# A hybrid attention and retention layer on eight cores: later loads, latents kept in SBUF, one table load

**Profiler page.** How to read it: one execution, slowest core, us unless ns; L and a number is a source line. 1 busy time by engine, 2 the same in 40 slices (tenths; PEclk the granted TensorE clock), 3 DMA queues, 4 the chain that set the end, 5 groups by cost and what they waited for, 6 DMA issues and landing times.

```text
span 2053.8 us, 34093 instructions; the slowest of 8 cores (2042.5 to 2053.8 us)
## 1 busy us (share of the span) xinstructions
PE 1919.5 (93%) x9942; PEld 898.2 (44%) x10080; DVE 878.7 (43%) x1789; ACT 1036.9 (50%) x2076; POOL 658.4 (32%) x967
## 2 busy tenths in 40 slices
PE   1789999879999999999988999999999999999998
PEld 1455555434334444443444444444444444444443
DVE  3566777674333545567666523122121313131121
ACT  4555756559999999887785212121211212121111
POOL 2455666442222424355334423030302111020202
PEclk9999999989999999999999999999999999999999
DMA  9766864351001323333437764040211313040101
GB/s 297 238 138 128 202 168 133 113 158 56 34 13 57 91 57 106 88 101 113 132 113 155 185 150 148 1 134 11 90 54 62 82 45 100 11 134 11 62 6 47
DMA packets 112395, 206.52 MB, mean 101 GB/s; under 512 B 59096, under 2 KB 62168, under 8 KB 107992
## 3 DMA queue, kind: packets, MB, share of 16 engines
q1 hardware_dynamic: 108472, 178.65, 27.9%
q0 software_dynamic: 3744, 25.69, 7.8%
HBM read 166.55 MB, written 48.76 MB: 105 GB/s over the span
## 4 chain that ended last, share of the span: by engine, by line
PE 82%; DMA 5%; SPq 3%; issue 3%; ACT 3%; DVE 2%; POOL 1%; POOLq 0%; DVEq 0%; ACTq 0%
PE bank L611 81%; SPq L581 3%; ACT PT L587 1%; PE bank L618 1%; DMA w1f<-w 1%; DMA Wd<-wd 1%; DMA wstage<-wout 1%; DMA yg_scr<-yn 1%; DMA Wu<-wu 1%; DVE PT L590 0%; SPq L584 0%; DMA ckTb<-ck_scr 0%; DMA kpb<-kp_scr 0%; ACT Np L587 0%; POOL bag L590 0%
## 5 line engine op out<-in xcount | busy, mean ns | idle before, releaser
L587 ACT ACTIVATE PT<-bank 128x512 bf16<-128x512 f32 (+1 forms) x1088 | 555.2, 587 | 53.1 <-PE bank L611 48.9
L611 PE MATMUL bank<-Q,KT 96*128 96x512 bf16 (+3 forms) x1152 | 402.3, 364 | 5.7 <-ACT PT L587 2.9
L611 PE MATMUL bank<-PT,V 128*128 128x512 bf16 (+3 forms) x1114 | 381.1, 361 | 16.9 <-DVE PT L590 7.6
L611 PE MATMUL bank<-h2T,Wg 128*128 128x512 bf16 x1408 | 333.5, 379 | 2.5 <-DVE bag L1292 1.5
L587 ACT ACTIVATE sgt<-bank 128x512 bf16<-128x512 f32 x176 | 104.9, 596 | 457.1 <-PE bank L611 438.6
L611 PE MATMUL bank<-h2T,Wu 128*128 128x512 bf16 x1408 | 332.1, 379 | 2.4 <-DVE mixt L598 1.4
L611 PE MATMUL bank<-Wd,h1T 128*128 128x512 bf16 x1376 | 303.0, 379 | 5.5 <-DMA Wd<-wd 3.8
L590 DVE TENSOR_TENSOR h1T<-bank,sgt 128x512 bf16<-128x512 f32 x176 | 121.5, 691 | 379.5 <-PE bank L611 365.1
L611 PE MATMUL bank<-W,hT 128*128 128x512 bf16 (+2 forms) x1263 | 258.9, 358 | 20.1 <-ACT W L587 7.3
L611 PEld LDWEIGHTS bank<-Wd,h1T 128*128 128x128 bf16 x1408 | 137.6, 98 | 170.3 <-issue 5.0
L611 PEld LDWEIGHTS bank<-PT,V 128*128 128x128 bf16 x1152 | 109.8, 97 | 233.4 <-issue 196.0
(11 more groups left out here) (165 smaller groups left out, 2102.7 us busy)
## 6 DMA issues: line engine op xcount, KB each, us to landing
xt<-x SPq DMA_DIRECT2D x64, 512.0 KB, 4.8
x_scr<-xt SPq DMA_DIRECT2D x32, 512.0 KB, 2.6
xa<-x_scr SPq DMA_DIRECT2D x32, 512.0 KB, 3.6
xb<-x_scr SPq DMA_DIRECT2D x32, 512.0 KB
out<-xb SPq DMA_DIRECT2D x32, 512.0 KB
waf<-w_ada SPq DMA_DIRECT2D x4, 2048.0 KB
wadab<-w_ada POOLq DMA_DIRECT2D x8, 1024.0 KB, 10.8
yg_scr<-yn SPq DMA_DIRECT2D x32, 256.0 KB, 9.0
```

The costliest lines, as they stand in the source:

```text
L587: return OP("act", lambda g: g.activation(out=out, in_=in_, func=func, **kw), r, w)
L611: x = g.matmul(out, lhsT=l, rhs=rh, start=st, stop=sp, **kw)
```

**Timings so far.**

- time, three runs: 2063.44 us median (2057.67 to 2324.44)
- profiled execution: 2055.5 us, span of the slowest core 2053.8 us
- spans of the eight cores: 2042.5 to 2053.8 us
- mean granted clock: 0.985 to 0.989
- TensorE, matmul: 1919.5 us busy, 93% of the span
- ScalarE, VectorE, GpSimd: 1036.9, 878.7 and 658.4 us busy
- chain that ended last: TensorE 82%, DMA 5%, sync queue 3%, issue 3%
- moved in the first slices of 51 us: 297, 238, 138, 128, 202 GB/s

**Reference program.**

```python
mod = silu(c) @ w_ada + b_ada
sh1, sc1, g1, sh2, sc2, g2 = split(mod, 6)
h = rmsnorm(x, pre_norm_mix) * (1.0 + sc1) + sh1
z = h @ w_in
cq, ckv, kpe, rq, rk, rv, rg = split(z)          # 384, 256, 32, 256, 256, 512, 512 columns
y_mla = rmsnorm(mla_group(cq, ckv, kpe, ...), mla_out_norm)   # causal, 8 heads, latent q and kv
y_ret = retention_group(rq, rk, rv, rg, ...)                  # 4 heads, chunks of 128
x = x + g1 * rmsnorm(concat(y_mla, y_ret) @ w_out, post_norm_mix)
h = rmsnorm(x, pre_norm_ffn) * (1.0 + sc2) + sh2
x = x + g2 * rmsnorm((silu(h @ w_gate) * (h @ w_up)) @ w_down, post_norm_ffn)
```

**Patch.** Loads that follow a set point: the second block's x, two constants of the mixing part and the table stores now wait for a given operation (casts of the second chunk of modulation weights; a late matmul). The output projection's weights are loaded one eighth at a time between the score matmuls of the first attention block, where before they were loaded together at the second. The later modulation weights are loaded one chunk per block, behind the scaling that follows the transposes of the next block, and the last chunk is used in the last block. The last block's latents are used from the buffers in which they are made, without the scratch tensors. The sine table is laid out so that one transfer loads it, in place of four. The transposes of the second block are recorded between the steps of the first. The search for a placement of buffers takes another start argument.

```diff
@@ -307,8 +307,8 @@
 
-    def place(self, times=None):
-        for seed in range(200):
+    def place(self, times=None, first=0):
+        for seed in range(first, first + 200):
             plan = self._place(seed, times)
@@ -656,11 +657,15 @@
 
+    scaled_by = [None]
+
     def load_x(sb):
...
             xt = S.buf("xt", D)
-            dma("sp", xt.v, dr["x"][(sb * 4 + j) * 128:(sb * 4 + j + 1) * 128, :], w=[xt])
+            x = dma("sp", xt.v, dr["x"][(sb * 4 + j) * 128:(sb * 4 + j + 1) * 128, :], w=[xt])
+            if sb == 1:
+                x.deps.update(held)
             lst.append(xt)
@@ -682,7 +687,10 @@
 
+        part = [-1]
+
         def scaled():
+            part[0] += 1
             if sb == 0:
@@ -694,7 +702,7 @@
             if sb == 1:
-                for c in range(8):
+                for c in range(2 * part[0], 2 * part[0] + 2):
                     if c % 2 == 0:
@@ -705,7 +713,7 @@
                 v = bcast(hT.v[:, c * 128:c * 128 + 1], [[D, 4], [1, 128]])
-                ts("dve", v, v, a1.v[:, c:c + 1], ALU.mult, sh1.v[:, c:c + 1], ALU.add, [(hT, j) for j in range(4)] + [a1, sh1], [(hT, (0, c))])
+                scaled_by[0] = ts("dve", v, v, a1.v[:, c:c + 1], ALU.mult, sh1.v[:, c:c + 1], ALU.add, [(hT, j) for j in range(4)] + [a1, sh1], [(hT, (0, c))])
         return hT, stats, scaled
@@ -802,17 +810,22 @@
 
-        def spread():
+        def spread(after):
 
             for k, t_ in enumerate((fC, fN, fS)):
-                dma("sp", bass.AP(dr["tab"].tensor, k * 128 * 512, [[512, 128], [1, 512]]), t_.v, r=[t_], w=[(tabD, k)])
+                where = [[512, 128], [1, 512]] if k == 0 else [[32 * 512, 8], [512, 16], [1, 512]]
+                x = dma("sp", bass.AP(dr["tab"].tensor, 128 * 512 + (k - 1) * 16 * 512 if k else 0, where), t_.v, r=[t_], w=[(tabD, k)])
+                x.deps.add(after)
         return Ct, St, tabD, spread
...
 
+    held = []
     for ch in range(4):
...
         for q in range(4):
-            cp(("dve", "act", "dve", "pool")[q], wb.v[:, q * 1024:(q + 1) * 1024], wa[ch].v[:, q * 1024:(q + 1) * 1024], [wa[ch]], [(wb, q)])
+            x = cp(("dve", "act", "dve", "pool")[q], wb.v[:, q * 1024:(q + 1) * 1024], wa[ch].v[:, q * 1024:(q + 1) * 1024], [wa[ch]], [(wb, q)])
+            if ch == 1:
+                held.append(x)
         lst = []
@@ -864,25 +877,30 @@
 
+    late = [None]
+
     def zmm(hT, j, gi, bk):
         a, n = groups[gi]
-        mm([(PS[bk][:, 0:n], hT.v[:, j * D + c * 128:j * D + (c + 1) * 128], W1v[gi][:, c, :], c == 0, c == 7, {}) for c in range(8)],
+        late[0] = mm([(PS[bk][:, 0:n], hT.v[:, j * D + c * 128:j * D + (c + 1) * 128], W1v[gi][:, c, :], c == 0, c == 7, {}) for c in range(8)],
            [hT, W1[gi]], [PSB[bk]])
...
     Wvf = S.buf("Wvf", 2 * 512)
-    dma("sp", Wvf.v.rearrange("p (c n) -> p c n", c=2), dr["wkv"][:, 512:1024].rearrange("(c p) n -> p c n", p=128), w=[Wvf])
+    x = dma("sp", Wvf.v.rearrange("p (c n) -> p c n", c=2), dr["wkv"][:, 512:1024].rearrange("(c p) n -> p c n", p=128), w=[Wvf])
+    x.deps.update(held)
     for c in range(2):
...
            [Wvf, smallc], [(Wv, c)])
-    dma("sp", Dm.v, dr["dmask"], w=[Dm])
+    x = dma("sp", Dm.v, dr["dmask"], w=[Dm])
+    x.deps.update(held)
     dma("sp", wk.v, dr["wkc"], w=[wk])
...
 
-    def ada_load(ch):
+    def ada_load(ch, after=()):
         wb = adab[ch] = adar()
-        dma("pool", wb.v, dr["w_ada"][ch], w=[wb])
+        x = dma("pool", wb.v, dr["w_ada"][ch], w=[wb])
+        x.deps.update(after)
 
@@ -1007,7 +1025,7 @@
         cp("dve", kpT.v[0:32, j * 128:(j + 1) * 128], PSbf[bk][0:32, 384:512], [PSB[bk]], [(kpT, j)])
-        if j == 3:
+        if j == 3 and sb < NSB - 1:
             dma("sp", dr["ckT"][sb], ckT.v, r=[ckT], w=[(ckD, sb)])
@@ -1098,8 +1117,11 @@
         def a():
-            ck = rg["ckTb"]()
-            dma("sp", ck.v, dr["ckT"][t], r=[(ckD, t)], w=[ck])
+            if t == NSB - 1:
+                ck = RS[t]["ckT"]
+            else:
+                ck = rg["ckTb"]()
+                dma("sp", ck.v, dr["ckT"][t], r=[(ckD, t)], w=[ck])
             for pair in pairs:
@@ -1115,14 +1137,16 @@
         def load():
-            box["cq"] = S.buf("cqTb", 1536, BF16)
-            dma("sp", box["cq"].v, dr["cqT"][s], r=[(cqD, s)], w=[box["cq"]])
+            if s == NSB - 1:
+                box["cq"] = RS[s]["cqT"]
+            else:
+                box["cq"] = S.buf("cqTb", 1536, BF16)
+                dma("sp", box["cq"].v, dr["cqT"][s], r=[(cqD, s)], w=[box["cq"]])
             box["C"] = S.buf("Cq", 512)
...
             dma("sp", box["C"].v, bass.AP(tab, s * 16 * 512, [[0, 8], [512, 16], [1, 512]]), r=[tabD], w=[box["C"]])
-            for hd in range(4):
-                dma("sp", box["S"].v[hd * 32:(hd + 1) * 32, :], bass.AP(tab, (128 + s * 16) * 512, [[128 * 512, 2], [512, 16], [1, 512]]), r=[tabD], w=[(box["S"], hd)])
+            dma("sp", box["S"].v, bass.AP(tab, (128 + s * 32) * 512, [[0, 4], [512, 32], [1, 512]]), r=[tabD], w=[box["S"]])
 
@@ -1158,9 +1182,12 @@
 
-        kp = S.buf("kpb", 512, BF16)
-        dma("sp", kp.v[64:96, :], dr["kpT"][:, t * 512:(t + 1) * 512], r=[(kpD, t)], w=[kp])
-        cp("act" if t % 3 == 2 and e == 0 else "dve", KT[t][e].v[64:96, :].rearrange("p (h n) -> p h n", h=4), bcast(kp.v[64:96, :], [[0, 4], [1, 512]]),
+        if t == NSB - 1:
+            kp, lo = RS[t]["kpT"], 0
+        else:
+            kp, lo = S.buf("kpb", 512, BF16), 64
+            dma("sp", kp.v[64:96, :], dr["kpT"][:, t * 512:(t + 1) * 512], r=[(kpD, t)], w=[kp])
+        cp("act" if t % 3 == 2 and e == 0 else "dve", KT[t][e].v[64:96, :].rearrange("p (h n) -> p h n", h=4), bcast(kp.v[lo:lo + 32, :], [[0, 4], [1, 512]]),
            [kp], [(KT[t][e], "pe")])
@@ -1185,8 +1211,6 @@
         R = RS[sb]
-        if 0 < sb < NSB - 1:
-            ada_load(ada_list[sb])
         if sb + 1 < NSB:
@@ -1194,11 +1218,13 @@
                     if part == 3:
+                        scale_h()
                         follow(j)
...
                     ada_load(ada_list[0])
-                xst(part)
-            scale_h()
+                if part < 2:
+                    xst(2 * part)
+                    xst(2 * part + 1)
         if sb == NSB - 1:
@@ -1210,6 +1236,8 @@
                 kstart(j)
+                if j == 0:
+                    ada_chunk(ada_list[sb])
             latents(sb, R, 3)
@@ -1223,23 +1251,21 @@
                 scale_h()
+                ada_load(ada_list[sb + 1], scaled_by)
             z_part(sb, hT, R, j)
...
                 xst(2 * j + 1)
-            if j == 1 and sb < NSB - 1:
+            if j == 1:
                 ada_chunk(ada_list[sb])
-                if sb == 2:
-                    ada_load(ada_list[NSB - 1])
-            if j == 3 and sb == 2:
-                ada_chunk(ada_list[NSB - 1])
         if sb == 0:
             ada_chunk(ada_list[sb])
+            ada_load(ada_list[1])
         if sb == 5:
...
         if sb == 1:
-            spread()
+            spread(late[0])
         hT = hT2
@@ -1310,11 +1336,14 @@
 
-    def load_wo():
-        for c in range(8):
+    last = {}
+
+    def load_wo(c):
+        if True:
             for hf in range(2):
                 f = S.buf("wstage", 512)
-                dma("sp", f.v, dr["wout"][c * 128:(c + 1) * 128, hf * 512:(hf + 1) * 512], w=[f])
+                x = dma("sp", f.v, dr["wout"][c * 128:(c + 1) * 128, hf * 512:(hf + 1) * 512], w=[f])
+                x.deps.add(last["s"])
                 ts("pool", Wo[c // 2].v[:, c % 2 * D + hf * 512:c % 2 * D + (hf + 1) * 512], f.v, ogh.v[:, c:c + 1], ALU.mult, 0.0, ALU.add, [f, ogh], [(Wo[c // 2], (c, hf))])
@@ -1418,10 +1447,9 @@
             fill += ql
+            fill = merge(fill, [_freeze(lambda: load_wo(c)) for c in range(8)])
             dens = 1.3
         else:
-            if si == 1:
-                load_wo()
             fill += (ql if si + 1 < NSB else []) + outproj(order[si - 1], yms[si - 1])
@@ -1449,7 +1477,7 @@
             for o, kb, c0 in parts:
-                mm([(PS[bk][:, o:o + 512 - c0], KT[t][h // 4].v[0:96, h % 4 * 512 + (kb % 4) * 128:h % 4 * 512 + (kb % 4 + 1) * 128],
+                last["s"] = mm([(PS[bk][:, o:o + 512 - c0], KT[t][h // 4].v[0:96, h % 4 * 512 + (kb % 4) * 128:h % 4 * 512 + (kb % 4 + 1) * 128],
                      Qcur.v[0:96, h * 512 + c0:(h + 1) * 512], True, True, {})],
@@ -1609,14 +1637,14 @@
         plan, best = S0.place(), None
-        for _ in range(ROUNDS):
+        for k in range(ROUNDS):
             S = Sched(plan)
...
                 best = (S.model_time, plan)
-            plan = S0.place(S.times()) or best[1]
+            plan = S0.place(S.times(), SEED * (k + 1)) or best[1]
         S = Sched(best[1])
```

More of the change, by code:

```diff
@@ L562 @@
 ROUNDS = 4
+SEED = 0
 def bcast(v, dims):
@@ L1092, in record @@
     fbank = zbank
+    RS = [{} for _ in range(NSB)]
     def one_by_one(lst, r, w):
@@ L1174, in record @@
```

(1 more changed line is left out.)

**Forecast.** The prediction took TensorE, mostly its matmuls, to bound the kernel, with gains only where it idles or runs slow early. Terms of 5, 4 and 10 us sum to 19 us off about 2059: 2040 us, range 2020 to 2058.

**Effect.** Change in run time: -0.87%.

The changed kernel takes 2044.0 us (median; the lowest of its runs 2041.45), the kernel before 2063.44 us. The ratio is 0.9913, with a 95% interval of 0.9895 to 0.9931: about 18 us faster.

A forecast was written before the change was run, and what follows sets the result against it.

The forecast's parts named there:

- start-up: Input projection's weights, waited for 27.71 us: holding back the second block's 2 MB of x clears their way, 5 us gained.
- the last block's latents: End of the first part: using them from SBUF removes a 5.17 us landing for keys and queries, 4 us gained.
- the first attention block: Output-projection weights' loads precede an 8.05 us latents' load; spreading them behind score matmuls wins 10 of 17 us lost.
- The way to a slower kernel that was named: Held x arrives behind all weights, block 1's transposes wait about 27.71 us more: about 2087 us; chance 0.03 slower by over 2%.
- The table in one load and the moved modulation weights: Single table load and later modulation weights: counted as nothing, since TensorE was nearly full there.

**Why the prediction was right.**

The prediction was 2040 us, as a sum of three gains (start-up 5, the last block's latents 4, the first attention block 10 us, 19 in all); measured were 2044.0 us and about 18 us. To place the gain I use the standstill of TensorE, an estimate from the records: the length of a stretch less what its matmuls need at the pace of the dense blocks, 0.216 us for 512 columns.

**The main cause: a stall in the first attention block, from 430 to 500 us.** The change cut the standstill of this window from 18.3 to 4.2 us, 14.1 of the 15.8 us that the two traces differ by. Counted by work, from the end of the sixth of the first part's eight blocks (its last tanh) to the last exponential of the first attention block, standstill fell from 45.0 to 33.0 us. Two parts make all of that: with the output projection's weights loaded in eighths and the last block's latents kept in SBUF, and nothing else, the kernel before came to 33.0 us too. With the weights loaded together again in the changed kernel it was 42.8 us, and the stretch took 259.3 us, as before the change. So the weights' loading is needed for the gain, and that is shown. It isn't enough: alone in the kernel before it emptied the window (6.0 us, on every core), but by work 42.2 us were left, since as much came back earlier.

**What made the stall.** The prediction counted 10 us here, as weights' loads in front of a latents' load, and had the right queue. Before, the weights were loaded together. Loads waited for staging buffers that GpSimd's casts give back, casts for their loads, and both engines work in order. In the worst 25 us GpSimd stood 4.45 us for a load with masks of attention behind, and TensorE waited 3.88 us for one such mask; the sync engine stood about 2 us for a cast with the last load of weights and one of latents behind, and TensorE waited 1.21 us for these latents. TensorE's granted clock was 0.73 there. So it was waits of two engines for each other as well as transfers; what lay behind TensorE's other waits in these 25 us, 3.03 and 3.29 us, stays open. Why these two loads took 8 us to land isn't shown. When the weights are loaded together again, part of the loss comes ahead of the first such load (4.8 us between 200 and 350 us), so a part of their worth is the order of the instructions and not the queue.

**It isn't a sum of parts, and part of the agreement is luck.** The prediction took it that what is won early stays won. The weights' loads alone left the whole at 2062 to 2063 us, no faster than before, and so did loads and latents together (ratio 0.9989): behind 600 us 11.7 us came back in either. No run shows why the changed kernel kept its gain and these did not. Taken out of the changed kernel one at a time, the loads, the latents and the holds cost about 8, 9 and 6 us, 23 in all where the whole change gave 18. Every edit makes the scheduler place and order everything anew. Another placement of the same changed kernel moved single stretches by up to 6 us, yet its whole stayed at 2041 us, so the time of the changed kernel is no luck of one placement. The kernel before was tried under one placement only. What one part is worth isn't settled to better than some 5 us.

**Start-up, counted as 5 us, did not come.** The step was that the second block's x, held back, clears the way of the input projection's weights. These weights left the chain of waits, but the chain now waits 36.86 us for the modulation weights, and nothing was won in the first 100 us (60.1 and 61.2 us of standstill). From 100 to 200 us it fell from 12.8 to 7.5, which was given back by 350 us (7.0 to 11.5); and it was 8.1 with the holds undone, and 9.0 with the weights' loads alone, an edit that changes nothing there. Up to the sixth block's last tanh it is 79.5 us before, 77.5 in the changed kernel and 77.4 with that edit. Without the holds the changed kernel is about 6 us slower, with 85.3 us up to that mark; that they make up for what the rest of the change costs there would explain it, but it is argued, since single marks of the first part move by 7 us without an edit to it. The way to a slower kernel that was named, the second block waiting for its held x, did not come about: its last tanh ended at 147.2 us, before at 150.3.

**Last block's latents, counted as 4 us.** The step was that their round trip through DRAM costs 4 us where they are made. In that stretch, 350 to 430 us, standstill fell by 1.1 us only. Putting the round trip back cost about 9 us, 5.5 of them as standstill from 430 to 500 us; by work it cost 2.7 us up to the end of the attention block, while adding this part to the weights' loads in the kernel before gained 9.2. That the reloads share the sync engine's queue with the weights would explain it; this is argued, not shown. The term was put in the wrong place: it belongs to the stretch of the same stall, where the two terms together, 14 us, met 12 to 14.

**The table in one load and the moved modulation weights, counted as nothing**, were not tried alone. The reason given, that TensorE was nearly full there, doesn't hold for the table: in the stall two of its loads, of 2.65 and 2.53 us on the sync engine, stand on the chain just ahead of loads of weights. The kernel with the weights' loads and the latents alone still has the four transfers, though, and cleared the stretch as far.

**What to carry to other kernels.**

When loads into a few staging buffers share an in-order queue with loads that TensorE needs soon, look at what the queue's engine waits for, not only at the bytes: one wait for a buffer to come free holds up everything behind it, and an engine that casts what arrives holds up its own later work too. Spreading such loads out can clear the stall and still gain nothing in the whole. A long total of waits says little until each wait is seen with the transfer behind it: of the sync engine's 11.6 us for GpSimd's casts, 7.9 came after the last load of weights was out. In a program whose scheduler orders everything anew, compare stretches by the work done in them, and run the kernel before and the changed one under a second placement each before giving microseconds to one part.

**What the runs showed of the hardware that was not expected.**

A load of the sine table as four transfers costs the sync engine four issues, which take as long each as the one that replaces them. Timeline of the sync engine, before and then changed:

```profile
436.11 2.65 SPq L581 DMA_DIRECT2D Sq<-tab_scr  x4
```

```profile
433.51 0.59 SPq L582 DMA_DIRECT2D Sq<-tab_scr  x1
```

That is 2.1 us less of the queue for each of eight blocks, though the bytes are the same, 256 KB. The transfers themselves also differ. Windows in which the sync engine had issued nothing else for some microseconds, before and then changed:

```profile
814.00:819.00 5.00, 4.94 (x24) 2.11 (x23) 4.96 (x4) 5.00 (x10) 0.94 (x1) 1.00 0.13 48
```

```profile
804.40:806.40 2.00, 2.00 (x11) 0.86 (x10) 1.99 (x2) 2.00 (x5) 0.00 (x0) 1.00 0.26 79
```

The four transfers kept the DMA engines 13% busy for these 5 us, about two of the 16, and moved 48 GB/s; the one transfer kept about four busy, at 79 GB/s. The outermost dimensions of their patterns are 2 and 4; that this is the reason was not tried. In the stall above, the 15% of 465 to 470 us look the same, 7 us behind such a load, so the loads behind may have waited for these two engines; that too is argued, not shown.

The Trainium skill, "DMA: Bandwidth & Descriptors", Rules for kernel authors, advises to coalesce many small transfers into one; the trace agrees in the issue time, and no run here shows what that is worth in the whole.
